# Earlier steps for a transposed read-back, and a buffer of its own for squared queries, in a one-core streaming-encoder kernel

**Profile.** The page is one execution under the profiler, slowest core; times in us unless marked ns, Lnnn a source line. Parts: engine busy times, 40 slices in busy tenths (PEclk is TensorE's granted clock), DMA queues, the critical chain, the costliest instruction groups (busy, mean ns, idle before and its releaser), DMA issues.

```text
span 1497.3 us, 31229 instructions
## 1 busy us (share of the span) xinstructions
PE 1459.7 (97%) x10634; PEld 1400.7 (94%) x10634; DVE 1035.9 (69%) x2235; ACT 700.1 (47%) x1577; POOL 259.3 (17%) x203
## 2 busy tenths in 40 slices
PE   7999999999999999999899999999998999999999
PEld 7999999999999999998899999999986788888888
DVE  6987857665688888887884534435277877777771
ACT  5433423427787777773362423414145544444440
POOL 0011111001334434443170000000011111111110
PEclk9999999999999999999999999999999999999999
DMA  6565655659855545555523222122345444443312
GB/s 239 168 206 215 214 179 196 219 191 328 301 185 154 170 150 169 169 169 166 176 90 105 76 75 92 51 99 69 94 140 178 122 131 131 124 110 103 106 51 78
DMA packets 215218, 224.20 MB, mean 150 GB/s; under 512 B 61488, under 2 KB 201776, under 8 KB 215088
## 3 DMA queue, kind: packets, MB, share of 16 engines
q1 hardware_dynamic: 202960, 213.19, 45.6%
q10 hardware_dynamic: 12128, 9.39, 1.9%
HBM read 136.33 MB, written 86.44 MB: 149 GB/s over the span
## 4 chain that ended last, share of the span: by engine, by line
PE 63%; DVE 5%; ACT 2%; DMA 1%; issue 1%; SPq 0%; POOL 0%; DVEq 0%; ACTq 0%
PE s_banks L790 22%; PE bank L1812 11%; PE bank L1464 11%; PE s_banks L1431 5%; PE s_banks L1762 3%; PE bank L1447 3%; PE bank L1794 2%; PE bank L1777 2%; PE bank L790 2%; PE bank L1798 2%; ACT m_p L1988 1%; DVE m_nmax L1865 1%; PE bank L1780 1%; DMA x_dram<-r_x 1%; DMA r_x<-xT_dram 1%
## 5 line engine op out<-in xcount | busy, mean ns | idle before, releaser
L1988 ACT ACTIVATE m_p<-s_banks,m_nm 128x192 f32<-128x192 f32 (+2 forms) x264 | 106.1, 414 | 193.0 <-DVE m_nm L1869 193.0
L1812 PE MATMUL bank<-m_y_hi,w_hi_a 128*128 128x256 f32 (+1 forms) x512 | 148.9, 291 | 2.8 <-DVE w_lo_a L910 1.9
L1812 PE MATMUL bank<-m_y_lo,w_hi_a 128*128 128x256 f32 (+1 forms) x512 | 143.8, 281 | 0.0
L1812 PE MATMUL bank<-m_y_hi,w_lo_a 128*128 128x256 f32 (+1 forms) x512 | 143.7, 281 | 0.0
L790 PE MATMUL bank<-a_hi,w_hi_a 128*128 128x352 f32 x384 | 123.6, 322 | 1.3 <-DVE a_out L690 1.1
L790 PE MATMUL bank<-a_hi,w_lo_a 128*128 128x352 f32 x384 | 123.9, 323 | 0.0
L790 PE MATMUL bank<-a_lo,w_hi_a 128*128 128x352 f32 x384 | 123.9, 323 | 0.0
L790 PE MATMUL s_banks<-b_hi,w_hi_b 128*128 128x352 f32 x336 | 111.2, 331 | 0.0
L1464 PE MATMUL bank<-r_y_hi,w_hi_a 128*128 128x264 f32 x384 | 109.3, 285 | 0.6 <-ACT r_std L1359 0.6
L1464 PE MATMUL bank<-r_y_lo,w_hi_a 128*128 128x264 f32 x384 | 109.1, 284 | 0.0
L1464 PE MATMUL bank<-r_y_hi,w_lo_a 128*128 128x264 f32 x384 | 108.8, 283 | 0.0
(11 more groups left out here) (216 smaller groups left out, 4605.3 us busy)
## 6 DMA issues: line engine op xcount, KB each, us to landing
w_raw_b<-weights_dram SPq DMA_DIRECT2D x26, 512.0 KB, 4.3
w_raw_a<-weights_dram SPq DMA_DIRECT2D x25, 512.0 KB, 4.4
sga_dram<-a_out SPq DMA_DIRECT2D x48, 176.0 KB, 3.0
r_xc_hi<-xc_hi_dram SPq DMA_DIRECT2D x32, 264.0 KB, 3.0
r_xc_lo<-xc_lo_dram SPq DMA_DIRECT2D x32, 264.0 KB, 3.1
r_xc<-xc_dram SPq DMA_DIRECT2D x32, 264.0 KB, 3.8
r_sg<-sga_dram SPq DMA_DIRECT2D x32, 264.0 KB, 3.5
r_x<-xT_dram SPq DMA_DIRECT2D x64, 132.0 KB, 2.1
```

Source lines behind the costliest of these rows:

```text
L1812: mm = nc.tensor.matmul(out_bank(ts, blk)[:, 0:width], w[pw][:, kt * P:(kt + 1) * P], (m.y_hi, m.y_lo)[px][tp][:, kt, 0:width], start=(n = ...
L1988: nc.scalar.activation(m.p[:, q, k, v0:192], s_banks[:, 2 * q + e, bp * 192 + v0:(bp + 1) * 192], ACT.Exp, bias=m.nm[:, q, k:k + 1], accum ...
```

**Starting point.**

- median of 3 executions: 1497.93 us (1496.34 to 1499.04)
- the profiled execution: 1499.04 us, with a span of 1497.3 us
- PE: 1459.7 us busy, 97% of the span
- PEld: 1400.7 us, 94%
- DVE: 1035.9 us, 69%
- ACT: 700.1 us, 47%
- POOL: 259.3 us, 17%
- granted TensorE clock, mean: 0.994 of full speed
- bytes moved by DMA: 224.20 MB, 150 GB/s

**Reference program.**

```python
def _layer_b(x, k_att, v_att, is_prompt, norm_g, w_in, q_norm, sink, w_out):
    u = _rmsnorm(x, norm_g) @ w_in              # 1024 -> 2048
    q, gate = jnp.split(u, 2, axis=-1)
    q = _rmsnorm(q.reshape(bsz, t, N_HEADS, HEAD_DIM), q_norm)
    ...                                          # windowed attention over q, k, v
    y = (o * jax.nn.silu(gate.astype(jnp.float32))).astype(x.dtype) @ w_out
    return x + y
```

**Modification.** Two edits, with their consequences.

The squares get a tile of their own, `m.q2`, 352 columns in what was a gap of the layout, so that no other tile moves. It is a single buffer: ACT may write square j only when DVE has added square j - 1. The waits of the squares on the stores of the gate blocks are gone, and one on `q2_added` is one higher.

The turns run on other slots. The read moves from the head of its slot to the end of the same slot, behind the `starts`, the load and the stores; the transposition moves from step 2 to step 1, the copy from step 3 to step 2; the write stays at step 3. The turn of the cached values moves from slots 8 to 11 of s = 1 to slots 12 to 15; the turn of the last 64 tokens moves from slots 12 to 15 of s = 1 to slots 0 to 3 of s = 6. The waits on the count of written tiles move with them.

```diff
-                    b(f"{tag}_gap1", [P, 696])
+                    b(f"{tag}_gap1", [P, 344])
+                    m.q2 = b(f"{tag}_q2", [P, PT])
...
             def body(s, par):
                 for j in range(2 * NB):
                     gate, blk = part(m, j)
-                    if m.heads:
-                        read_turn(eng, s, j)
                     if isinstance(s, int) and (s, j) in starts:
                         starts[s, j]()
...
                     else:
+                        read_turn(eng, s, j)
                         write_turn(eng, s, j)
...
                             eng.wait_ge(m.evacuated, 2 * NB * t + j + 1)
-                            if j < 2:
-                                need(eng, m.stored[place(m, NB + j)], 16 * (NB // 2) * t)
-                            need(eng, m.q2_added, NB * t + j - 1)
-                            nc.scalar.activation(m.out[:, j % 2, :], m.q[:, j, :], ACT.Square).then_inc(m.q2_done, 1)
+                            need(eng, m.q2_added, NB * t + j)
+                            nc.scalar.activation(m.q2[:, :], m.q[:, j, :], ACT.Square).then_inc(m.q2_done, 1)
...
-                nc.vector.tensor_copy(m.qacc[:, :], m.out[:, 0, :]).then_inc(m.q2_added, 1)
+                nc.vector.tensor_copy(m.qacc[:, :], m.q2[:, :]).then_inc(m.q2_added, 1)
...
-                nc.vector.tensor_tensor(m.qacc[:, :], m.qacc[:, :], m.out[:, q % 2, :], ALU.add).then_inc(m.q2_added, 1)
+                nc.vector.tensor_tensor(m.qacc[:, :], m.qacc[:, :], m.q2[:, :], ALU.add).then_inc(m.q2_added, 1)
...
             if not isinstance(s, int):
                 return [j // 4] if j % 4 == step else []
-            return [j // 4] if s == 1 and j >= NB and j % 4 == step else []
+            if s == 1:
+                return [3] if j == 12 + step else []
+            return [0] if s == PN and j == step else []
 
         def turned(s, i):
 
-            return i - 2 if isinstance(s, int) else s * 4 + (i - 6)
+            if isinstance(s, int):
+                return 0 if s == 1 else 4 * (PN - 2) + 1
+            return s * 4 + (i - 7)
...
         def turn(eng, s, j):
-            for i in turns(s, j, 2):
+            for i in turns(s, j, 1):
...
         def copy_turn(eng, s, j):
-            for i in turns(s, j, 3):
+            for i in turns(s, j, 2):
...
-                eng.wait_ge(b1.v_written, 16 * (4 * (PN - 2) + 2))
+                eng.wait_ge(b1.v_written, 16 * (4 * (PN - 2) + 1))
                 tile(0, 0)
                 values_rows(0, 0)
                 tile(1, 1)
...
             def gate_first():
                 eng.wait_ge(b1.qms_done, PN)
+                eng.wait_ge(b1.v_written, 16 * (4 * (PN - 2) + 2))
                 tile_gate(1, 1)
```

More of the change, by code:

```diff
@@ L1548, in turns, with turn_width @@
                 return [j // 4] if j % 4 == step else []
-            return [j // 4] if s == 1 and j >= NB and j % 4 == step else []
+            if s == 1:
+                return [3] if j == 12 + step else []
+            return [0] if s == PN and j == step else []
         def turned(s, i):
-            return i - 2 if isinstance(s, int) else s * 4 + (i - 6)
-        def turn_width(s, i):
-            return SAMPLE if isinstance(s, int) and i == 3 else P
+            if isinstance(s, int):
+                return 0 if s == 1 else 4 * (PN - 2) + 1
+            return s * 4 + (i - 7)
+        def turn_width(s):
+            return SAMPLE if isinstance(s, int) and s == PN else P
         def read_turn(eng, s, j):
             for i in turns(s, j, 0):
-                n, width = turned(s, i), turn_width(s, i)
+                n, width = turned(s, i), turn_width(s)
                 need(eng, b1.v_turned, n)
-                if isinstance(s, int) and i == 2:
+                if isinstance(s, int) and s == 1:
                     eng.wait_ge(r.k_stored, 16 * RN)
@@ L1590, in write_turn @@
             for i in turns(s, j, 3):
-                n, width = turned(s, i), turn_width(s, i)
+                n, width = turned(s, i), turn_width(s)
                 eng.wait_ge(b1.v_copied, n + 1)
                 if isinstance(s, int):
-                    dst = A["vt"][0:P, :] if i == 2 else A["vt"][WINDOW + TOTAL - width:WINDOW + TOTAL, :]
+                    dst = A["vt"][0:P, :] if s == 1 else A["vt"][WINDOW + TOTAL - width:WINDOW + TOTAL, :]
                 else:
```

**After the run.** The kernel now needs 2.3% more time.

The changed kernel took 1532.64 us (median of 4 executions, 1531.83 to 1533.82) against 1498.43 us for the kernel before (4 executions, 1496.34 to 1499.04): a ratio of 1.0231, with a 95% interval of 1.0213 to 1.0249. That is 34.2 us more, where 28.0 were forecast; the range of 1515 to 1538 holds it. Its profiled execution took 1533.93 us with a span of 1532.2, so 34.9 us of span are to be found.

The account below looks back on a forecast made before the run. The prediction took PE, busy without a hole in the loop, to bound the kernel, so the change could only make it wait: 5.8 + 7.5 + 10.5 + 4.2 = 28.0 us of loss, forecast 1526 us, range 1515 to 1538.

Parts of the forecast that it names:

- The squares: 0 us: ACT's squares: waiting for one addition more, up to 0.4 us later, is absorbed by the slot's 3.96 us; 0 us.
- The fallback price: Squares, if DVE's slack did not absorb the later square: 0.4 us a step, 2 us in all.
- The turns at slots 0 and 4: 0 us: Loop, slots 0 and 4: the moved read still lands before PE wants it at the end of slots 1 and 5; 0 us.
- The turn at slot 8: 0 us: Loop, slot 8: read lands at 907.7 to 908.1, just before PE's want at 908.14; 0 us, four times 1.0 at most.
- The turn at slot 12: 4 x 1.45 = 5.8: Loop, slot 12: read queued behind gate and query stores, PE waits 1.45 us in each of four steps; 5.8 us.
- The turn of s = 1: 7.5: s = 1, end of slot 12: read behind the stores of states lands at 805.1, wanted at 797.61; 7.5 us.
- The turn of s = 6: 10.5: s = 6, end of slot 0: read behind 16 loads lands at 1076.1, wanted at 1065.64; 10.5 us.
- The clock: 4.2 us: Behind the two long waits, s = 1 and s = 6: PE at half clock, 2 x 2.1 = 4.2 us; short waits none.
- the rival of 1532 to 1537: Loop: the four short waits cost clock too, four times 1.5 to 2.7 us more; chance 0.20.
- The read overtakes: Loop: reads land in time, only the two long waits and their clock stay; 22.2 us, 1520; chance 0.12.
- not on PE's path: All moved reads: PE finds the data there in s = 1 and s = 6 too; time stays at 1498; chance 0.05.
- faster: Whole stage: earlier copy and lifted store waits bring input loads earlier; 1494 at best; chance 0.02.

Follow-up runs that it names:

- turns_only: The changed kernel with the squares as they were before, so the turns' edit alone; 1525.36 us, ratio 1.0180 to the kernel before.
- states_read_first: The changed kernel with only the read of s = 1 issued ahead of the ten stores of states; 1525.11 us, ratio 1.0181 to the kernel before.
- squares_only: The kernel before with the squares' edit alone (own tile, single buffer), turns untouched; 1503.30 us, ratio 1.0040 to the kernel before.
- start_read_first: The changed kernel with only the read of s = 6 issued ahead of the 16 loads; 1522.33 us, ratio 1.0169 to the kernel before.
- mended_double: The changed kernel with reads at the head of their slots and two buffers for the squares; 1500.05 us, ratio 1.0015 to the kernel before.

**Why the prediction was right and where it was not.**

Direction, mechanism and place of the reads were right, and the steps forecast for them stand in the trace. One step failed, and one that was put at nothing cost a little.

- **"The squares: 0 us."** This failed. Its working reads the square of slot 7 and the addition in s = 3, and takes "DVE is under half busy" from the loop. For the loop it held: the evacuations of slots 8 and 9 keep their distance. But in s = 1 POOL works beside DVE, and there the addition measured 1.48 us (766.89) in the trace of before already, with only 0.96 us to spare. The step cost 6.1 us: 4.25 of waiting at exactly the head sum that the prediction names as its weak place, and 1.8 of clock behind it. The fallback price, "0.4 us a step, 2 us in all", was worked out from the loop too.
- **The turns at slots 0 and 4: 0 us.** Right. There is no wait behind slots 1 and 5.
- **The turn at slot 8: 0 us.** Almost. The prediction let the read land at 908.1 with the 0.4 us of the squares, for a want at 908.14. It was issued at 923.67 - 17.34 = 906.33, as forecast (906.29), and landed 1.9 us later instead of 1.8. PE's weight load waited 0.2 to 0.35 us behind slot 9 in each step, and the four cost 0.8 us, within the 4 x 1.0 us that the prediction gave as the most.
- **The turn at slot 12: 4 x 1.45 = 5.8.** The waits were right: 22.4 - 7.18 - 9.11 = 6.1 us, 1.53 each. The landing took 1.9 instead of 1.8. The loop cost 8.1: besides the waits, 0.8 behind slot 9, 0.6 (4 x 0.16) by which a matmul's record hides idle time, and about 0.1 us a step that no view names. In turns_only, without the wait behind slot 9, it was 7.2.
- **The turn of s = 1: 7.5.** It was 7.2, by two errors that cancelled. The read was issued sooner than forecast (805.66 less the 5.15 us by which everything was late is 800.5, not 802.1), for the first of the ten stores was issued a microsecond sooner (797.71 - 5.15 = 792.56, 793.55) and the stores behind it closer; and it took 4.3 us to land, not 3.0. The place is confirmed by states_read_first.
- **The turn of s = 6: 10.5.** It was 9.1. The read was issued 5.3 us behind PE's want (1094.34 - 1089.04), not 7.2, since `start` itself began sooner: the last write of values that it waits for landed in 1.5 us, against 3.1 before. This comes with the turns' edit, for that write took 3.55 us in squares_only and 1.53 in turns_only; through what, no run tested. The landing took 3.9 us, not 3.3. The Trainium skill's ring order (DMA: Bandwidth & Descriptors, Queues, rings and completion order) had argued for a late landing against 1.8 us, and the 3.9 us of the trace agree. The place is confirmed by start_read_first.
- **The clock: 4.2 us.** 3.0 + 2.4 = 5.4 us behind the two waits, the upper end of what it gave (2 x 2.7), and a third stretch of 1.8 us behind the head sum. That the loop's waits cost none was right, and the rival of 1532 to 1537, which held the measured time, is right in its number only: its mechanism is absent (clock 1.00 in the loop).
- **The other rivals.** "The read overtakes" fell with the four short waits, "not on PE's path" and "faster" with the six. The upside that "faster" priced did not exist: mended_double, free of both losses, is no faster than the kernel before.

The sum by these terms, for the forecast's 28.0: loop 8.1 for 5.8, s = 1 7.2 for 7.5, s = 6 9.1 for 10.5, clock 7.2 for 4.2, the head sum's wait 4.3 for 0. That is 35.9. The changed kernel's trace enters the stage 0.8 us early and gains 0.1 us elsewhere in it, which leaves 35.0, for a measured 34.85. That the forecast came within 7 us owes something to luck: the wait of s = 6 was put 1.4 us too high, while the loop, the clock and the head sum were put too low.

**What to carry to other kernels.**

When an edit is costed as hidden, read the cover in every section in which the edit runs, not in the loop alone: a peeled first step may have another engine at work that lengthens the very instruction you counted. A transfer that is moved to the end of its slot is queued behind all that its queue issues there, so ask for each slot when it can be issued and when its reader wants it; ten stores and 16 loads ahead of it cost waits of 7 and 9 us here. A buffer count is a distance between two engines: going from two to one took away the slack that had kept DVE ahead of PE beside the same low parts.

**What the runs showed of the hardware.**

- A DVE instruction with two operands in SBUF, 0.52 us alone, took up to 2.72 us beside a POOL instruction of about 2.4 us that reads two; one with an operand in PSUM stayed at 0.53, and one that began beside a POOL memset of 0.95 us took its usual 0.57.
- A pause of PE of 4.25 us was followed by a stretch at the lower clock level; the step was 1.8 us longer than the pause. Behind pauses of 7.18 and 9.11 us it was 3.0 and 2.4 us longer. Around four pauses of 1.5 us the granted clock stayed at 1.00.
- A read of 64 KB that landed in 1.8 to 2.1 us in the loop, there too right behind three block stores, took 4.3 us behind ten stores of states and three block stores.
